# A two-layer encoder kernel: more idle products on TensorE at the start, and half of a state-space convolution placed earlier

## What was changed

The start waits for the first constant, the ones, and makes four idle products of the ones with themselves; then it waits for all six constants as before. In the state-space layer, `own_chunk(1)` takes the place of the one idle product ahead of `earlier_chunks(0)`.

```diff
-WARM = {"start": 1, "choice": (2, 4), "ranks": 1, "regrouping": 2, "last table": 2, "last up": 2, "recurrence": 1}
+WARM = {"start": 4, "choice": (2, 4), "ranks": 1, "regrouping": 2, "last table": 2, "last up": 2}
...
+            pe.wait_ge(const_ready, 1)
+            for _ in range(WARM["start"]):
+                mm(ps[:, 7, :], ones[:], ones[:].unsqueeze(1).to_broadcast([P, 4, P]), start=True, stop=True)
             pe.wait_ge(const_ready, 6)
-            keep_warm(7, WARM["start"])
             turn_first()
...
             own_chunk(0)
             pe.wait_ge(z_used, 1)
-            keep_warm(BANK[0], WARM["recurrence"])
+            own_chunk(1)
             earlier_chunks(0)
             turn_outputs(0)
-            own_chunk(1)
             unit(0, 0, first=True)
             unit(1, 0, first=True)
             earlier_chunks(1)
```

## What the kernel has to compute

```python
def reference(x, ...):
    h = x
    for i in range(2):
        hn = rms_norm(h, norm_mix[i])
        mix = chunked_rel_attention(hn, ...) if i == 0 else s5_mixer(hn, ...)
        h = h + mix
        h = h + hierarchical_moe(rms_norm(h, norm_ffn[i]), ...)
    return rms_norm(h, norm_final)

def s5_mixer(h, ...):
    ...
    # 64 groups of 16 channels, each driving a 64-dim complex diagonal state
    _, _, x_re, x_im = lax.associative_scan(_complex_affine_combine, (a_re, a_im, bu_re, bu_im), axis=1)
    y = einsum('blgp,gcp->blgc', x_re, c_re) - einsum('blgp,gcp->blgc', x_im, c_im)
    y = gelu(y.reshape(b, s, D) + d_skip * h)
    a, g = split(y @ w_out, 2)
    return a * sigmoid(g)
```

## The kernel as it stood

| | before |
|---|---|
| median of 3 runs (lowest, highest) | 685.24 us (684.5, 692.91) |
| the profiled execution's own time | 691.31 us |
| span of the profiled execution | 689.6 us |
| mean granted TensorE clock | 0.936 |
| TensorE matmul, busy | 601.1 us (87%) |
| DMA queue q1, share of 16 engines | 91.8% |
| chain that ended last | PE 65%, DMA 22% |
| first product on states (`earlier_chunks`) | starts at 396.42 us, after 1.54 us of idle time that VectorE's `xk` ends |

### One profiled run, no edit

One profiled execution on the slowest core, in us unless ns is written; L12 is line 12 of the kernel. 1 busy time (PEld: TensorE's weight loads), 2 busy tenths in 40 slices (PEclk: granted clock), 3 DMA queues, 4 the chain that ended last, 5 costly groups with the idle time before them and its releaser, 6 DMA issues.

```text
span 689.6 us, 13309 instructions
## 1 busy us (share of the span) xinstructions
PE 601.1 (87%) x5555; PEld 403.0 (58%) x5555; DVE 198.1 (29%) x502; ACT 138.2 (20%) x311; POOL 189.0 (27%) x225
## 2 busy tenths in 40 slices
PE   7999999999899988979598789999998489949683
PEld 5887887887466666656264555447564165526331
DVE  3233434156232123102133860128303002301113
ACT  3012214233121121111113112104221102102013
POOL 1001040160899997880780000031000000000001
PEclk9999999999998999799699999999999859969998
DMA  9996996895998999999999999958899999999994
GB/s 299 347 355 125 333 312 174 281 409 217 403 395 343 409 422 421 418 422 419 423 393 398 384 347 369 424 249 306 331 423 423 423 424 422 376 423 425 421 395 124
DMA packets 90531, 248.41 MB, mean 360 GB/s; under 512 B 28372, under 2 KB 61428, under 8 KB 66788
## 3 DMA queue, kind: packets, MB, share of 16 engines
q1 hardware_dynamic: 89188, 242.68, 91.8%
q0 software_dynamic: 880, 4.26, 1.5%
q10 hardware_dynamic: 400, 0.57, 0.4%
HBM read 242.29 MB, written 5.20 MB: 359 GB/s over the span
## 4 chain that ended last, share of the span: by engine, by line
PE 65%; DMA 22%; SPq 5%; DVE 3%; issue 2%; ACT 1%; POOL 1%; DVEq 0%; POOLq 0%
DMA ring<-in_moe_w_up 13%; PE ps L2174 11%; PE ps L1864 9%; DMA ring<-in_moe_w_down 8%; PE ps L2519 8%; PE ps L2011 6%; PE ps L2212 5%; PE ps L1867 4%; PE ps L1924 4%; SPq L547 4%; PE ps L2007 2%; PE ps L2263 2%; PE ps L1843 1%; PE ps L1963 1%; PE ps L1889 1%
## 5 line engine op out<-in xcount | busy, mean ns | idle before, releaser
L2174 PE MATMUL ps<-ring,xg 128*32 128x256 f32 x1536 | 108.9, 408 | 29.2 <-DMA ring<-in_moe_w_up 28.8
L2174 PEld LDWEIGHTS ps<-ring,xg 128*32 128x32 f32 x1536 | 58.7, 117 | 69.9 <-issue 44.7
L2212 PE MATMUL ps<-ring,hidT 128*32 128x512 f32 x440 | 58.8, 633 | 12.7 <-DMA ring<-in_moe_w_down 9.5
L1864 PE MATMUL ps<-xnT,ring 128*128 128x256 f32 x256 | 59.8, 391 | 0.8 <-DVE xnT L1310 0.8
L1570 DVE SCALAR_TENSOR_TENSOR y_split<-ps,gslot,y_split 128x512 fp32r<-128x512 f32 x30 | 21.2, 747 | 124.5 <-ACT y_split L1152 117.9
L2519 PE MATMUL ps<-ring,yT 128*128 128x512 f32 x128 | 55.8, 595 | 0.0
L1864 PEld LDWEIGHTS ps<-xnT,ring 128*128 128x128 f32 x256 | 49.4, 196 | 9.2 <-DVE xnT L1310 1.2
L963 POOL TENSOR_TENSOR xh<-x,normw 128x1024 f32<-128x1024 f32 x1 | 2.4, 2365 | 169.5 <-DVE x L1560 169.5
L1565 DVE TENSOR_TENSOR hid<-sg,ps 128x256 f32<-128x256 f32 (+1 forms) x18 | 7.2, 399 | 138.9 <-ACT sg L1124 123.9
L2011 PE MATMUL ps<-pick,xn 128*128 128x256 f32 x192 | 44.0, 382 | 0.0
L2519 PEld LDWEIGHTS ps<-ring,yT 128*128 128x128 f32 x128 | 24.2, 191 | 29.8 <-issue 29.8
(11 more groups left out here) (403 smaller groups left out, 955.5 us busy)
## 6 DMA issues: line engine op xcount, KB each, us to landing
ring<-in_moe_w_up SPq DMA_DIRECT2D x56, 1024.0 KB, 16.6
ring<-in_moe_w_down SPq DMA_DIRECT2D x51, 1024.0 KB, 15.1
ring<-in_moe_w_gate SPq DMA_DIRECT2D x43, 1024.0 KB, 12.8
ring<-in_attn_w_qkv SPq DMA_DIRECT2D x10, 1024.0 KB, 11.8
ahead_gu<-in_moe_w_gate SPq DMA_DIRECT2D x8, 1024.0 KB, 15.8
ring<-in_ssm_w_out SPq DMA_DIRECT2D x8, 1024.0 KB, 12.0
ahead_gu_next<-in_moe_w_gate SPq DMA_DIRECT2D x7, 1024.0 KB, 21.6
ring<-in_attn_w_o SPq DMA_DIRECT2D x4, 1024.0 KB, 11.1
```

Source lines behind the costliest of these rows:

```text
L1864: ins = mm(ps[:, u % 3, 0:T], w[:, c // HPS, kt, (c % HPS) * P:(c % HPS + 1) * P], xnT[:, kt, :], start=(kt == 0), stop=(kt == KT - 1))
L2174: ins = mm(ps[CAP * h:CAP * (h + 1), GUB, F * half:F * (half + 1)], p.xg[:, c, CAP * (ROUND * r + h):CAP * (ROUND * r + h + 1)], w, start= ...
L2212: ins = mm(ps[CAP * h:CAP * (h + 1), DNB + b, :], hidT[:, r, j, CAP * h:CAP * (h + 1)], w, start=(j == 0), stop=(j == FT - 1), tile_positi ...
```

## Timing with the edit

New time over old: 1.0046, so close to no change.

| | before | after |
|---|---|---|
| median, 17 runs each (lowest, highest) | 686.46 us (683.68, 692.91) | 690.5 us (686.05, 693.74) |
| ratio to before, 95% interval | | 1.0046 (1.0023 to 1.0068) |
| the profiled execution's own time | 691.31 us | 690.15 us |
| span of the profiled execution | 689.6 us | 688.4 us |
| mean granted TensorE clock | 0.936 | 0.928 |

The kernel became slower by 0.46%, 3.2 us (1.6 to 4.7; the ratio less one, times 686.46; the two medians alone lie 4.0 us apart). The two profiled executions show the opposite, 689.6 against 688.4 us, because the one of before is 4.8 us above its own median while the one of after is at its median. So a difference between these two traces is first of all a difference between two executions.

The account below looks back on a forecast made before the run. TensorE was taken to bound the kernel at both changed places, though the experts' loads carry part of the chain. 685.24 - 2.8 (recurrence) - 1.5 (start) = 680.9 us, likeliest 681.0, between 677.5 and 684.2 us.

Parts of the forecast that it names:

- 1.5 us won at the start: Start: four idle products speed TensorE up, so turns and first 16 products run faster though starting later; 1.5 us won.
- 2.8 us in the recurrence: State-space layer: net gain counted for placing the second own chunk ahead of the first half's state products; 2.8 us.
- The step that failed there: Start: turns would start 1.8 us late but take about 2.1 us instead of 3.68, 16 products 3.5 instead of 5.85.
- The 4.1 us: State-space layer: w_out units begin about 4.1 us later than yT allows; moving the second own chunk removes that.
- The 2 us for the units: State-space layer: the low-clock stretch, 0.68 from 402 to 406 us, falls on the units and takes back some 2 us.
- strongest way to the other side: Idle products hold turns to 9.4 us without faster TensorE, 3.9 us lost; low clock eats the recurrence's gain: 689 us.

Follow-up runs that it names:

- second trace of before: The kernel before, unchanged, run and profiled again as another kernel: 686.73 us, ratio 1.0001 (0.9977 to 1.0024) to the kernel before.
- new order alone: Kernel before with only own_chunk(1) moved ahead of earlier_chunks(0), replacing the idle product, start unchanged: 688.36 us, ratio 1.0028 (0.9999 to 1.0057).

## Afterwards

### Why the prediction was wrong

It forecast 681.0 us, 1.5 us won at the start and 2.8 us in the recurrence, the state-space stage. Measured were 690.5 us; by the ratio, the kernel is 3.2 us (1.6 to 4.7) slower than before.

The main cause is the number of idle products at the start. The four alone, with the recurrence left as it was, made the kernel 2.6 us slower (1.0 to 4.3), most of the whole loss; two in the same place gave a ratio of 1.0008 (0.9982 to 1.0034), eight made it 5.0 us slower (3.2 to 6.7). x is there at 4.55 us, but TensorE turns (transposes) it only when the idle products are through, at 6.51 us with four and at 10.72 us with eight. The attention layer that follows, in which TensorE works without a break, passes the delay on: the turns behind it start at 141.8 us with two products, at 142.8 us with four alone and at 146.7 us with eight.

The step that failed there is the one that took the turns to wait for x until 5.55 us and the 16 products behind them, the first of the attention layer, to take 5.85 us. Both were true of the one execution that had been profiled, which was 4.8 us above the kernel's median. In a second trace of the same kernel the turns start at 4.55 us and the 16 products take 3.72 us and end at 12.55 us; with the four products they end at 13.17 and, in the trace of the start alone, at 13.48 us. The full speed that the four buy was forecast nearly rightly (turns in about 2.1 us, measured 1.95; 16 products in about 3.5 us, measured 3.72). But in the 16 products TensorE reaches it with one idle product too, in that execution and in the traces of both kernels that changed the recurrence alone; there is little left to win, and the hold remains. With eight products the traces account for 4.8 of the 5.0 us. With four they account for only 0.6 to 0.9 us of the 2.6, just under the low end of its interval; whether the rest is chance or another cost stays open.

The Trainium skill (TensorE: Matmul & The Clock Gate, "What's actually happening") says that the number of slow products at a kernel's start varies from run to run. The traces agree: the same 16 products behind one idle product took 5.85 us in one execution and 3.72 us in another.

In the recurrence, the prediction took the place of the second own chunk (`own_chunk(1)`), between the turns of the first half's outputs and the first unit of products with w_out, to cost 4.1 us, and the low clock to take back some 2 us of that. These two terms give 2.1 us; the 2.8 us that it counted do not follow from them. The 4.1 us failed for the same reason as the start: the profiled execution had the chunk from 401.67 to 406.67 us, with a wait of 1.15 us in it. In the second trace of before it takes 2.73 us, and the move brings the first unit nearer to the start of the turns by only 1.75 us (2.80 against 4.55). Nor is that wait the chunk's own: it stands at one place of TensorE's instruction stream, as the last section shows, and in the new order that place lies within the state products (`earlier_chunks(0)`). That the chunk fits ahead of the first states was right, with 1.67 us to spare after the change. The 2 us for the units were right too: their first 16 products take 8.69 us after the change and 9.36 us with the new order alone, against 7.13 us. What the prediction lacks is that the state products and the turns come later as well: from VectorE's first scan, with which the making of the states begins, to the turns it takes 10.6 us after the change and 11.1 us with the new order alone, against 9.6 us, in part by that wait, 0.41 and 1.45 us long here. Together the stage up to the second half's state products takes 0.8 us more in the trace of after (22.03 against 21.25) and 2.0 us more in that of the order alone (23.22).

So the old place of the own chunk was not idle cost: it kept TensorE at work while ScalarE copied yT and while the clock was low. With the chunk there, the low stretch lasts 6.8 us in the second trace, where it ends while the chunk runs, and 3.4 us in the first; with the chunk gone it lasts 10.2 us, after the change as with the new order alone, and the units pay. By the times, the new order alone is 1.9 us slower (0.1 faster to 3.9 slower). That it does not bring the forecast 2.8 us is shown; that it costs is what the traces say, and the times leave it just open. With idle products in three gaps the units were at full speed again (7.03 us) and the kernel came out at 1.0000 (0.9982 to 1.0018), no better than before. That the longer low stretch follows from the idle gaps fits these traces but was not isolated from the wait in the instruction stream.

The prediction's strongest way to the other side, 689 us, came nearer the measured time, but not by its path at the start: it held the turns back to 9.4 us with the engine no faster behind, while they were held to 6.51 us and ran at full speed.

The range was too narrow for the same reason as the centre was off: it was built around gains of one execution.

### What to carry to other kernels

Before pricing a gain of a microsecond or two from one trace, compare the profiled execution's own time with the median: what is dear in a trace that lies 4.8 us above it may be cheap in the others. Idle products ahead of a load must be through when the load lands; from there on each of them delays the work it was to speed up. And work that stands behind a chain of short waits may be cheap where it stands: moved out, it leaves the low clock and the idle time to the work behind it. A wait for issue within a piece of work may belong to its place in the instruction stream; moving the work then moves other work onto it.

### What the runs showed of the hardware that was not expected

Between the turns of the last attention rows and the state-space layer's first scan all eight traces run the same work, yet it took from 244.9 us (141.89 to 386.81 us, with the new order alone) to 249.5 us (142.13 to 391.58 us, with the new order and three idle products in its gaps): chance in this stretch is larger than either half of the change.

At the start the granted clock reads 1.00 while products run at the lower level. The one idle product of before took 2.08 us at 2.69 us, in a window with a clock of 1.00 (the last three figures of the first row are clock, DMA share and GB/s); the same product took 1.13 us in the state-space stage:

```profile
2.69:4.80 2.11, 2.08 (x2) 0.50 (x2) 0.19 (x1) 0.08 (x1) 0.83 (x1) 1.00 0.87 329
...
393.76 1.13 PE L1843 MATMUL ps<-ident_t,ones 128*128 128x512 f32 x2
```

The first entry of that trace's clock record stands at 14.35 us. Ahead of it the speed is read from the products' lengths, not from the clock's column.

In all three traces with both own chunks in one run TensorE waits for "issue" within the state products, and in the first trace of before within the second own chunk; in the other four traces no such wait stands in the stage. In all four it stands ahead of the same record of TensorE's products, the 3,360th. The profile also has a DMA queue that it calls "instruction" (q8), with 46 packets of 16 KB. The packet that landed last before TensorE went on, and the wait:

| kernel | packet (us) | TensorE goes on (us) | waited (us) |
|---|---|---|---|
| before, first trace | 400.58 to 401.69 | 403.23 | 1.15 |
| after | 396.00 to 397.14 | 398.59 | 0.41 |
| new order alone | 392.55 to 393.68 | 395.12 | 1.45 |
| new order, idle products in its gaps | 397.59 to 398.72 | 400.16 | 1.72 |

In each TensorE goes on 1.4 to 1.6 us after the packet's end. The Trainium skill (Runtime: NRT & Kernel Launch, "Instruction fetch mechanics") says that an engine's instructions come in blocks by a DMA queue of their own and that this is mostly hidden. The traces agree with both: 46 packets, and in this stage a wait in four of eight traces. So these waits belong to a place in the stream of instructions, and the new order put the state products there.
